# Folding the Fourier branch's input weights on VectorE, moving that projection first, and carrying fewer shifted copies and broadcast rows

## What was changed

"f" moves to unit 40, ahead of "xa". The host lays out columns j and 256-j of each group side by side. VectorE writes their difference to `odd` and their sum in place into the slot. TensorE then multiplies the cosine part with the sums and the sine part with the differences, 64 stationary columns each, and adds a product of four columns a chunk (column 128 of each group). The product is one bank; one turn instead of two follows, and the channel transform has half as many products. U's last part, the windows of the core's own tokens, is now carried for two shifts by DMA; the others are copies made by ScalarE from partitions 0 to 31. The bias and the scale rows (b_ada, g_post) are read as one row each and spread by TensorE.

```diff
--- before.py
+++ after.py
@@ -40,7 +40,9 @@
 NC, NO = TC // L, (T - TO) // L
 NG = (NC + NO) // L
 NW = TO + L - 1
-NQ = NC + NO + NW
+NF = NC + NO
+NQ = NF + NW
+NS0 = NW + L - 2
 TU = TC + T
 GB = 4
 NB = G // GB
@@ -52,9 +54,10 @@
 UC = 1024
 V_BADA, V_GPRE, V_CONV, V_END = 0, 32, 48, 72
 EXT = 2 * PB
-
-
-ORDER = ["gate0", "xa", "ca", "za", "ba", "gl00", "pa0", "pa1", "gl01", "f", "zc", "fw", "gl20", "pc0", "pc1", "gl21",
+NODD = 4
+
+
+ORDER = ["gate0", "f", "xa", "ca", "za", "ba", "gl00", "pa0", "pa1", "gl01", "zc", "fw", "gl20", "pc0", "pc1", "gl21",
          "zb", "gate1", "gl10", "gl11", "glua", "glub", "pb0", "pb1", "wo0", "wo1"]
 ADA = [("ada", q) for q in range(4)]
@@ -109,6 +112,7 @@
         place_at = max(out_at, state[2 * b - 3] + 3 if b > 1 else 0)
         put(out_at, "out", b)
         put(place_at, "place", b)
+        put(place_at + 3, "near", b)
         state[2 * b] = max(state[2 * b], place_at + 5)
         state[2 * b + 1] = max(state[2 * b + 1], state[2 * b] + 6)
     put(state[0] - 2, "turned", 0)
@@ -119,14 +123,13 @@
         if s < NB - 1:
             put(state[s] + 2, "turned", 2 * s + 2)
         put(state[s] + 6, "y", s)
+    put(POS["xa"] + 2, "turn", "f")
+    put(POS["xa"] + 4, "fourier")
     put(POS["za"] + 3, "turn", "conv")
     put(POS["gl00"] + 3, "turn", "ba")
-    put(POS["zc"] + 2, "turn", "f0")
-    put(POS["zc"] + 3, "turn", "f1")
-    put(POS["zc"] + 5, "fourier")
-    put(POS["fw"] + 3, "spread", 0)
     put(POS["gl20"] + 3, "turn", "yc")
-    put(POS["gl10"] + 2, "spread", 1)
+    for n, what in enumerate((("spread", 0), ("spread", 1), ("post", 0), ("post", 1))):
+        put(POS["gl11"] + 1 + 2 * n, *what)
     put(POS["pb0"], "turn", "z")
     put(POS["pb1"] + 3, "turn", "m0")
     put(POS["wo0"] + 3, "turn", "m1")
...
@@ -216,8 +219,7 @@
     perm = keep("perm", [128, 128])
     dftt_at = keep.p
     dftt = keep("dftt", [128, TT, 2 * TO])
-    dftw_at = keep.p
-    dftw = keep("dftw", [128, 2, 2, FGW])
+    dftw = keep("dftw", [128, 2, FGW])
     ho = keep("ho", [128, KD, TO])
     hf_at = keep.p
     hf = keep("hf", [128, KD, 2 * TO])
...
@@ -283,22 +285,21 @@
     r = Region(ev_at)
     ev = r("ev", [128, 2, 2, 512])
     prod = r("prod", [128, 512])
-    vT_at = r.p
     vT = r("vT", [128, 512])
     cy = r("cy", [128, 512])
     silu = r("silu", [128, 512])
     aT = nc.alloc_sbuf_tensor_at("aT", [128, KW, TO], F32, offset=dftt_at)
     m = r("m", [128, 2, 512])
-    gate = nc.alloc_sbuf_tensor_at("gate", [128, 2, 512], F32, offset=dftw_at)
-    fm = nc.alloc_sbuf_tensor_at("fm", [128, KW, TO], F32, offset=vT_at)
-    ycT = nc.alloc_sbuf_tensor_at("ycT", [128, KW, TO], F32, offset=hf_at)
+    gate = nc.alloc_sbuf_tensor_at("gate", [128, 2, 512], F32, offset=hf_at)
+    odd = nc.alloc_sbuf_tensor_at("odd", [128, NODD, FG, FGW // 2], F32, offset=ev_at)
     r = Region(hf_at)
-    fs = r("fs", [128, UC])
-    fT = r("fT", [128, KW, 2 * TO])
+    fs = r("fs", [128, 512])
+    fT = r("fT", [128, FG, 2 * TO])
+    fm = r("fm", [128, KW, TO])
+    ycT = r("ycT", [128, KW, TO])
 
     r = Region(h_at)
     gs1 = r("gs1", [128, 2, 512])
-    ball = r("ball", [128, 2, 512])
     gall = r("gall", [128, 2, 512])
     xr = r("xr", [128, 2, 512])
     o = r("o", [128, 2, 512])
...
@@ -371,12 +378,12 @@
         def late_loads():
 
             sp.wait_ge(u_used, len(PIECES))
+            for n, src in enumerate((b_ada[0:1, 2 * D:3 * D], g_post[0:1, :])):
+                sp.dma_start(lrow[0:1, n].rearrange("p j h c -> p (j h c)"), src).then_inc(row_in, 16)
             for half in range(2):
-                p = slice(64 * half, 64 * half + 64)
-                pair = lambda q: q.rearrange("a (j h c) -> a j h c", j=2, h=2)[:, :, half, :]
-                for dst, src in ((ball, b_ada[0:1, 2 * D:3 * D]), (gall, g_post[0:1, :])):
-                    sp.dma_start(dst[p, :, :], pair(src).to_broadcast([TO, 2, 512])).then_inc(late_in, 16)
-                sp.dma_start(xr[p, :, :], pair(x[0, 0:TO, :])).then_inc(late_in, 16)
+                for j in range(2):
+                    at = j * UC + half * 512
+                    sp.dma_start(xr[64 * half:64 * half + 64, j, :], x[0, 0:TO, at:at + 512]).then_inc(late_in, 16)
 
 
         piece_at = {}
@@ -517,26 +524,31 @@
         def main_unit(u, name, r):
             a, n = ACC[name], units_of(name)
             if r == 0:
-                pe.wait_ge(acc_out, a - 1 + (name == "f"))
+                pe.wait_ge(acc_out, a - 1)
                 if name in ready:
                     pe.wait_ge(*ready[name])
             if name == "wo0" and r == 4:
                 pe.wait_ge(tn_out, EARLY_TURNS + TURN["m1"] + 1)
             if name == "xa" and r == 0:
                 pe.wait_ge(ho_done, 1)
+            if name == "f" and r == 0:
                 pe.wait_ge(u_sb, 1)
-            if name == "f" and r == 0:
-                pe.wait_ge(h_done, KD + 1)
             xs = stationary["gl"] if name in ("glua", "glub") else \
                 (lambda k: ho[:, k, :]) if units_of(name) == 8 and name[:2] != "wo" else stationary[name[:2]]
             for kk in range(2):
                 k = 2 * r + kk
                 f = dict(start=(k == 0), stop=(k == 2 * n - 1))
                 w = arrived(2 * u + kk)
-                for hh in range(2):
-                    if name == "f":
-                        last = mm(acc[:, (a + hh) % 2, :], hf[:, k, :], w[:, hh * 512:hh * 512 + 512], **f)
-                    else:
+                if name == "f":
+                    pe.wait_ge(parts_done, k + 1)
+                    by_group = lambda q: q.rearrange("p (g j) -> p g j", g=FG)
+                    mm(acc[0:64, a % 2, :], hf[:, k, 0:TO], w[:, 0:512], **f)
+                    mm(acc[64:128, a % 2, :], hf[:, k, TO:2 * TO], odd[:, k % NODD].rearrange("p g j -> p (g j)"),
+                       start=(k == 0), stop=False)
+                    last = mm(by_group(acc[64:128, a % 2, :])[:, :, 0], hf[:, k, 0:TO], by_group(w[:, 512:UC])[:, :, 0],
+                              start=False, stop=(k == 2 * n - 1))
+                else:
+                    for hh in range(2):
                         last = mm(acc[64 * hh:64 * hh + 64, a % 2, :], xs(k), w[:, hh * 512:hh * 512 + 512], **f)
                 last.then_inc(w_used, 1)
@@ -557,6 +569,7 @@
             b, half = s // 2, s % 2
             pe.wait_ge(u_in, 8 * L * (b + 1))
             pe.wait_ge(u_in2, 8 * L * (b + 1))
+            pe.wait_ge(near_done, b + 1)
             pe.wait_ge(v_done, n + 1)
             if n:
                 pe.wait_ge(s_rd, n)
...
@@ -591,10 +604,9 @@
 
         def turn(what):
             turn_bank(EARLY_TURNS + TURN[what])
-            if what in ("f0", "f1"):
-                pe.wait_ge(acc_out, ACC["f"] + 2)
-                n0 = 4 * int(what[1])
-                src = [fs[:, n * 128:(n + 1) * 128] for n in range(n0, n0 + 4)]
+            if what == "f":
+                pe.wait_ge(acc_out, ACC["f"] + 1)
+                src = [fs[:, n * 128:(n + 1) * 128] for n in range(4)]
             else:
                 if what in ("m0", "m1"):
                     j = int(what[1])
@@ -612,20 +624,28 @@
 
             turn_bank(EARLY_TURNS + TURN["fourier"])
             by_group = tn[:, :].rearrange("p (g k t) -> p k g t", g=FG, k=2)
-            parts = fT[:, :, :].rearrange("p (g j) c -> p j g c", j=2)
             for kb in range(2):
-                n = 0
-                for jb in range(2):
-                    for t in range(2):
-                        last = mm(by_group[:, kb], dftw[:, jb, t, kb * 128:(kb + 1) * 128],
-                                  parts[:, jb, :, t * TO:(t + 1) * TO], start=(n == 0), stop=(n == 3))
-                        n += 1
+                for part in range(2):
+                    last = mm(by_group[:, kb], dftw[:, part, kb * 128:(kb + 1) * 128],
+                              fT[:, :, part * TO:(part + 1) * TO], start=(part == 0), stop=(part == 1))
             last.then_inc(tn_ps, 1)
 
+        def row_spread(n, j, start):
+
+            for h in range(2):
+                last = mm(tn[64 * h:64 * h + 64, :], selg[0:1, 0, :], lrow[0:1, n, j, h, :], start=start, stop=True)
+            last.then_inc(tn_ps, 1)
+
         def spread(j):
-            turn_bank(EARLY_TURNS + TURN[(j,)])
+            turn_bank(EARLY_TURNS + TURN[("spread", j)])
             pe.wait_ge(acc_out, ACC[f"gate{j}"] + 1)
-            mm(tn[:, :], selg[:, :, :].rearrange("p h t -> p (h t)"), rows[:, :], start=True, stop=True).then_inc(tn_ps, 1)
+            pe.wait_ge(row_in, 32)
+            mm(tn[:, :], selg[:, :, :].rearrange("p h t -> p (h t)"), (rows, rows1)[j][:, :], start=True, stop=False)
+            row_spread(0, j, False)
+
+        def post(j):
+            turn_bank(EARLY_TURNS + TURN[("post", j)])
+            row_spread(1, j, True)
 
         for step in PLAN:
             kind = step[0]
...
@@ -790,9 +808,6 @@
             else:
```

(99 more changed lines are left out.)

## What the kernel has to compute

```python
def _fourier_mix(f):                       # 4 groups of 256 columns
    fg = f.astype(jnp.float32).reshape(bn, t, FFT_GROUPS, FFT_GW)
    y = jnp.fft.fft2(fg, axes=(1, 3), norm='ortho').real
    return y.reshape(bn, t, W_FFT).astype(f.dtype)

mod_x = jax.nn.silu(c) @ w_ada[l] + b_ada[l]
sh_x, sc_x, gt_x = jnp.split(mod_x[:, None, :], 3, axis=-1)
h_x = _rmsnorm(x, g_pre[l]) * (1 + sc_x) + sh_x
xa, ba, ca, za, u, zb, f, zc, gl = _split_proj(h_x @ w_in[l])
ya = _conv_branch(xa, ba, ca, za, conv_w, True) @ proj_a
y = jax.nn.gelu(y_ssm + ssm_d * u)         # y_ssm: bidirectional scan of u
y = (y @ glu_wa) * jax.nn.sigmoid(y @ glu_wb) * jax.nn.silu(zb)
yb = y @ proj_b
yc = ((_fourier_mix(f) @ fourier_w) * jax.nn.silu(zc)) @ proj_c
g = jax.nn.sigmoid(gl)
m = g[0] * ya + g[1] * yb + g[2] * yc
o = m @ w_out
out = x + gt_x * _rmsnorm(o, g_post[l])
```

## The kernel as it stood

| what | value |
|---|---|
| median of 3 runs | 800.63 us |
| the profiled execution's own time | 799.01 us |
| its span on the slowest core (core 1) | 797.2 us |
| spans of the 8 cores | 786.0 to 797.2 us |
| busy: TensorE, VectorE, GpSimd, ScalarE | 698.7, 374.1, 228.3, 106.2 us |
| moved by DMA | 239.72 MB, mean 301 GB/s |
| VectorE busy in 180 to 200 us | 0.00 us |
| VectorE's last operation on hf (the stationary operand of "f") before the scan begins | 166.0 us |
| first product of unit 40 on TensorE (of "xa") | 181.94 us |
| weight load of a 128x64 stationary operand, mean | 144 ns |
| U<-uS, 64 transfers of 79.5 KB, issue to landing | 9.7 us (ScalarE's queue), 8.2 us (GpSimd's) |

### Profiler output for the unedited kernel

One profiled execution on the slowest core, in us unless ns is written; L12 is line 12 of the kernel. 1 busy time (PEld: TensorE's weight loads), 2 busy tenths in 40 slices (PEclk: granted clock), 3 DMA queues, 4 the chain that ended last, 5 costly groups with the idle time before them and its releaser, 6 DMA issues.

```text
span 797.2 us, 9433 instructions; the slowest of 8 cores (786.0 to 797.2 us)
## 1 busy us (share of the span) xinstructions
PE 698.7 (88%) x3416; PEld 302.6 (38%) x3416; DVE 374.1 (47%) x1123; ACT 106.2 (13%) x207; POOL 228.3 (29%) x325
## 2 busy tenths in 40 slices
PE   0699999879999999999999999999996687659874
PEld 0476443323444444544445454444442121112110
DVE  1365449930645547538744448575864661000001
ACT  4540000101101200111101111110111010000001
POOL 1520000231434625335341335452463200013100
PEclk9999999988888888899999999999998899988887
DMA  8999999999997999889987978999999999999993
GB/s 263 328 325 325 339 321 337 324 305 315 336 321 216 316 284 247 304 288 287 348 286 241 294 254 258 330 273 349 333 303 192 347 344 315 344 319 342 336 329 109
DMA packets 74610, 239.72 MB, mean 301 GB/s; under 512 B 9052, under 2 KB 14660, under 8 KB 73796
## 3 DMA queue, kind: packets, MB, share of 16 engines
q1 hardware_dynamic: 65472, 230.73, 90.2%
q10 hardware_dynamic: 7556, 5.78, 3.0%
q0 software_dynamic: 1536, 2.61, 1.8%
HBM read 233.35 MB, written 0.52 MB: 293 GB/s over the span
## 4 chain that ended last, share of the span: by engine, by line
PE 57%; DMA 22%; issue 11%; DVE 7%; SPq 1%; ACT 0%; POOL 0%; ACTq 0%; DVEq 0%; POOLq 0%
PE acc L540 21%; DMA wslot<-stream 20%; PE up L492 10%; PE up L493 5%; PE states L570 4%; PE acc L538 3%; PE acc L436 3%; DMA U<-uS 2%; PE vturn L552 2%; PE states L588 2%; PE states L492 1%; PE up L458 1%; PE states L458 1%; DVE SE L1269 1%; DVE U L1276 1%
## 5 line engine op out<-in xcount | busy, mean ns | idle before, releaser
L540 PE MATMUL acc<-wslot,ho 128*64 128x512 f32 x768 | 197.3, 646 | 14.3 <-DMA wslot<-stream 13.5
L1269 DVE TENSOR_TENSOR SE<-states,E 128x352 f32<-128x352 f32 x64 | 30.6, 519 | 207.1 <-PE states L570 206.8
L492 PE MATMUL up<-h,uslot 128*128 128x512 f32 x192 | 106.1, 636 | 0.0
L540 PEld LDWEIGHTS acc<-wslot,ho 128*64 128x64 f32 x768 | 51.3, 144 | 125.6 <-issue 86.5
L436 PE MATMUL acc<-wslot,cs 128*2 128x512 f32 x384 | 65.3, 631 | 16.4 <-DMA wslot<-stream 16.3
L908 POOL TENSOR_TENSOR Bp<-Bq,A 128x256 f32<-128x256 f32 x32 | 19.9, 623 | 164.0 <-PE vturn L552 164.0
L1354 DVE TENSOR_TENSOR o<-o,gate 128x512 f32<-128x512 f32 x2 | 1.4, 692 | 125.0 <-ACT sq L775 125.0
L493 PE MATMUL up<-h,uslot 128*128 128x256 f32 x192 | 60.0, 396 | 0.0
L493 PEld LDWEIGHTS up<-h,uslot 128*128 128x128 f32 x192 | 38.3, 199 | 49.5 <-issue 49.5
L540 PE MATMUL acc<-wslot,mT 128*64 128x512 f32 x128 | 40.7, 722 | 8.4 <-DMA wslot<-stream 7.9
L570 PE MATMUL states<-U,VT 128*64 128x159 f32 x512 | 43.8, 317 | 4.3 <-DMA U<-uS 4.3
(11 more groups left out here) (287 smaller groups left out, 923.5 us busy)
## 6 DMA issues: line engine op xcount, KB each, us to landing
wslot<-stream SPq DMA_DIRECT2D x408, 512.0 KB, 13.9
uslot<-u_stream SPq DMA_DIRECT2D x32, 256.0 KB, 13.1
xn<-x SPq DMA_DIRECT2D x4, 1024.0 KB, 11.9
U<-uS ACTq DMA_DIRECT2D x32, 79.5 KB, 9.7
U<-uS POOLq DMA_DIRECT2D x32, 79.5 KB, 8.2
cn<-ctx SPq DMA_DIRECT2D x2, 1024.0 KB, 20.1
bcs<-ssm_bc ACTq DMA_DIRECT2D x8, 256.0 KB, 7.8
dftw<-dft_w ACTq DMA_DIRECT2D x1, 512.0 KB, 25.7
```

What stands on the lines that cost most here:

```text
L492: mm(main, w, h[:, k, 0:T], start=(k == 0), stop=(k == KD - 1))
L540: last = mm(acc[64 * hh:64 * hh + 64, a % 2, :], xs(k), w[:, hh * 512:hh * 512 + 512], **f)
L1269: tt(SE[:, part, :].rearrange("p (c n) -> p c n", c=EXT), far_, E8[:, c, part, :].unsqueeze(2).to_broadcast([128, PB, 2 * NG, L]), ALU.mult)
```

## Timing with the edit

Run time went down by 2.5%.

The kernel after takes 781.65 us (median of 4 runs, 780.46 to 783.01) against 801.0 us before (798.71 to 804.54, 4 runs): ratio 0.9753, 95% interval 0.971 to 0.9795, about 19.4 us faster. The prediction had 787.5 us in a range of 778 to 797. The profiled execution took 780.46 us, its span is 778.7 us on core 1.

A forecast was written before the change was run, and what follows sets the result against it. TensorE (400 to 500 us) and saturated transfers (to about 192 us, from 500 us) take turns as the limit. Savings 10 + 2.5 + 6 - 3 = 15 us, taken as 13, gave 787.5 us, range 778 to 797.

The forecast's parts named there:

- That TensorE set the pace before 500 us and that its time would come back there: 400 to 500 us: TensorE busy 98.94 of 100 us; its savings return as far as 25 us of DMA idle allow.
- The saturation that the forecast took for granted up to 192 us: Start of the kernel: the 16 DMA engines are saturated up to about 192 us, and again from 500 us.
- The size of the fold: Unit "f" on TensorE: products save net about 10 us, one turn and half the L620 products 2.5; VectorE charged 2.
- 0.15 us for the four-column product: TensorE in "f": estimated addition per chunk from the 144 ns weight load, 2.4 us for 16 chunks.
- That VectorE would just keep up, for 2 us: Before "f": 2.8 us of folding per unit against arrival every 3.3 us; 2 us charged for start and state steps.
- The size of the transfers: DMA: rows and table, 1.25 MB at the stream's pace, save 4 us; copies 2; ScalarE waiting on near copies costs 1.
- The 2 us taken off because part of TensorE's gain would meet a saturated stream: Weight stream: part of TensorE's gain hits saturated transfers, so the 15 us sum is taken as 13 us.
- The sum: Whole kernel: 10 + 2.5 + 6 - 3 = 15 us saved, taken as 13 us.
- The way to slower: In "f": in-place fold slower than arrival, TensorE waits for all 16 chunks, state steps start later; 809 us.
- The feared 2 us for a pair: VectorE's fold: an operation pair takes 2 us or more while GpSimd works beside it.

## Afterwards

### Why the prediction held, and which of its sizes was wrong

The main cause of the 19.4 us is twofold, in nearly equal parts. TensorE's work on "f" shrank, and with "f" moved out of it the stretch in which TensorE had held up the weight stream let the stream run; and the transfers themselves took less time. With the fold and the move alone the kernel took 0.9876 of the time before, 9.9 us of 798 (5 to 15 us by the 95% interval), and with everything 0.9741, another 10.8 us. By core spans at equal clock on that chip the two are 11.2 and 10.6 us.

- **That TensorE set the pace before 500 us and that its time would come back there.** Right. With the fold and the move alone the DMA share from 400 to 500 us was 0.99 to 1.01 on all 8 cores, against 0.85 to 0.89 before, at a granted clock of 1.00 in both. The saturation that the forecast took for granted up to 192 us is there from 40 us on: before, on core 1, the share was 0.92 from 0 to 40 us and 1.00 to 1.04 in the windows from 40 to 192 us. With everything but the fold and the move it was 0.85 on a core of 776.5 us; with both it was 0.98 on the same core, at 760.7 us.
- **The size of the fold: 10 us of products, 2.5 us behind them, less 2 us for VectorE.** Right for the sum, with terms off on both sides; the 2.5 us measured 2.3 (the channel transform 1.7, a turn 0.6). A chunk took 0.98 us instead of 1.78 at a clock of 1.00, so 13 us for 16; the forecast priced it from a row that mixed clocks (0.86 over 192 to 400 us, 1.00 over 400 to 500 us) and allowed 0.15 us for the four-column product. Against that stands a wait that it left out: TensorE waited 3.6 to 6.5 us for GpSimd's additions ahead of the transposed weights (its tile Bp) with "f" early, at most 1.1 us with "f" late. Measured together with what follows, the fold and the move gave 9.6, 11.2 and, on top of the transfers, 8.6 us.
- **That VectorE would just keep up, for 2 us.** Right in size. TensorE's waits for the fold were 0 us on the slowest core of the kernel after, and 0 to 6.5 us over the cores and executions that fold.
- **The size of the transfers: 4 us for rows and table, 2 us for the copies, less 1 us for ScalarE.** This is the step that failed. They measured 10.6 us on top of the fold and 13.6 us without it, where the forecast had 5. On one chip, on cores at a mean clock of 0.96 or more, the rows were worth 6.0 us and the shifted copies 6.2 us. The rows had been priced by bytes at the weight stream's pace, 1.0 MB or 3.2 us, but without the broadcast reads the stream's queue was busy 4.5 to 5.9 us less, in two pairs of profiles: a byte of them was dearer than one of the stream (4.4 to 5.7 us for each of the 1.03 MB, against 3.1). The copies had been marked down because their packets are short (1.70 KB a packet on q0, against 3.52 KB on the stream's queue); but the queue that carries only such copies had used 5.2 us a MB against 3.1 for the weight stream, and with the carried shifts the two small queues (q10 and q0 of the page) were busy 8.6 us less (36.5 to 27.9), while the time outside the queues rose by 5.5 us, so that 6.2 us were left of it and of what the stream's queue gained. The quarter megabyte of table belongs to the fold.
- **The 2 us taken off because part of TensorE's gain would meet a saturated stream.** Possible. Taken first, the fold gave 11.2 us and the transfers 13.6 us, 24.8 in all; together they gave 21.8 and 22.2 us (793.0 to 771.2 and 787.5 to 765.3 us). The 3 us between are of that size, but the two first figures are from different chips, whose levels differ by 5 us, so it is not shown.
- **The sum.** The terms as written, 10 + 2.5 + 6 - 3, are 15.5 us and not 15 (15.2 with 9.7 for the products). The range of 19 us was wide enough to hold the result; its middle was 5.9 us too high, nearly all of it by the transfers.
- **The way to slower, a fold slower than the weights' arrival for all 16 chunks.** Did not happen: 0.68 us an operation. The feared 2 us for a pair was reached beside GpSimd's work, but in five operations of 32 only (0.96 to 1.21 us).

Why the move and the fold go together was not in the forecast. With "f" at unit 40 but unfolded, TensorE waited up to 7.2 us for the second bank, which ScalarE had not yet emptied, and cores at a mean clock of 0.96 or more took 765.8 us, 5.5 below the kernel before, although they had the smaller transfers too, which gave 12 us elsewhere. The one-bank form of "f" is what makes its early place free of that wait.

The whole-kernel sums of one pair of profiles would have misled. From before to after, the stream's queue fell from 717.2 to 696.7 us (medians of the 8 cores) and the two small queues by 9 us, while the time outside the queues stayed at 39 to 41 us, as if the transfers were all of it. Taking the fold and the move back out of the kernel after shows their part: on one die, on another chip, the spans rose by 12.4 us, and the time outside the queues from 30.5 to 36.7 us.

Shorter pieces did not make a byte of the copies dearer: q0 took 5.2 us a MB before, at 1.70 KB a packet, and 4.8 after, at 1.41 KB. Both are above the stream's 3.1 us, so the copies have to be priced as measured.

What stays open is how the gain divides on cores at a low clock. On one chip the fold on top of the transfers was worth 13.9 us there, on another the fold alone 5.8 us. Those cores get their low clock in different stretches, for instance 0.81 from 200 to 340 us in the kernel before and 0.81 from 500 to 620 us, at a DMA share of 0.88, on a core with the fold and the move alone; what each stretch costs was not separated.

### What to carry to other kernels

Price every class of transfer by its own queue and not by the stream's pace: the queue's share times the span, divided by its megabytes; here q0 before had 1.1% of the bytes (2.61 of 239.72 MB) and 1.9% of the stream's queue time (13.5 us against 717.2). Take that as an upper bound: here 8.6 us less of queue time for the copies came with 6.2 us. Look for the windows in which TensorE is full and the DMA share well under 1 (here busy 98.94 of 100 us at 0.85), and add up the idle: here 15 us of it in one stretch took up the 9 to 11 us that the fold gave. When an operand is moved earlier in a fixed plan, check which accumulation banks it needs at its new place, who empties them, and which waits behind its new place grow.

### What the hardware showed that was not expected

TensorE's granted clock stood at 0.81 for whole windows: from 200 to 340 us of the kernel before on core 1 all seven windows of 20 us read 0.81, with TensorE busy 19.35 to 20.00 us of each. It had stood at 1.00 up to 170 us, was 0.54 from 170 to 175 us, with TensorE busy only 4.5 of the 10 us from 165 to 175, was 0.81 from 185 us and again 1.00 from 350 us, with TensorE busy for all of the 10 us from 340 to 350. What sets these levels no run shows. They can differ within a die at one time: over 320 to 400 us of one execution of the kernel before with the fold and the move alone, cores 0 and 1 stood at 1.00 and cores 2 and 3, of the same die, at 0.81. Cores 0 and 2 of it:

```profile
320.00:400.00 80.00, 78.19 (x432) 37.98 (x430) 49.09 (x140) 9.14 (x20) 33.86 (x55) 1.00 1.01 328
320.00:400.00 80.00, 80.00 (x376) 36.99 (x376) 42.66 (x120) 8.29 (x19) 28.67 (x44) 0.81 0.93 274
```

The mean clock goes by pairs of cores. In that execution the spans and clocks were, in the order of the cores:

```
us     762.7 760.1 805.6 805.9 760.6 758.2 798.4 796.6
clock  0.971 0.965 0.904 0.905 0.970 0.976 0.910 0.905
```

Cores 0 and 1, 2 and 3, 4 and 5, 6 and 7 go together (within 0.006 of clock here, and within 0.016 in every execution listed for these runs), and the pairs differ by up to 48 us, more than twice the whole effect of the change. Comparing cores of equal mean clock brought that scatter down to a few microseconds from 0.925 up (the middle half of the cores of the kernel before spans 3.1 to 4.9 us on each chip), where the chips still differ by up to 6 us; below 0.92 it did not, with 800.5 and 817.3 us for the same kernel on two chips.
